# Moving the last block of gate projections of an encoder layer into the steps of scan and attention

**Trace summary.** One profiled execution on the slowest core, in us unless ns is written; L12 is line 12 of the kernel. 1 busy time (PEld: TensorE's weight loads), 2 busy tenths in 40 slices (PEclk: granted clock), 3 DMA queues, 4 the chain that ended last, 5 costly groups with the idle time before them and its releaser, 6 DMA issues.

```text
span 1831.7 us, 23383 instructions
## 1 busy us (share of the span) xinstructions
PE 1714.6 (94%) x9064; PEld 1071.7 (59%) x9064; DVE 710.2 (39%) x1350; ACT 685.7 (37%) x1509; POOL 662.0 (36%) x534
## 2 busy tenths in 40 slices
PE   8999999999999888999889999999999999888987
PEld 5879877786434434343368798777864444343432
DVE  5518788324222212121255187883242122121211
ACT  4565787754111111111145656877541111111110
POOL 6688776884000000000066887768830000000000
PEclk9999999999999999999999999999999999999999
DMA  6444312366999999999934443113669999999996
GB/s 259 179 157 170 139 55 85 138 275 247 398 418 427 428 428 427 427 428 428 393 115 168 161 165 135 64 75 142 272 259 397 427 427 427 428 428 427 427 428 262
DMA packets 40039, 528.51 MB, mean 289 GB/s; under 512 B 4297, under 2 KB 7113, under 8 KB 8177
## 3 DMA queue, kind: packets, MB, share of 16 engines
q1 hardware_dynamic: 39888, 526.89, 70.1%
q0 software_dynamic: 32, 0.02, 0.0%
HBM read 525.82 MB, written 1.06 MB: 288 GB/s over the span
## 4 chain that ended last, share of the span: by engine, by line
PE 76%; DVE 14%; ACT 5%; issue 5%; POOL 0%; DMA 0%; SPq 0%; DVEq 0%; ACTq 0%
PE PS L1102 25%; PE PS L1133 12%; PE PS L740 7%; PE PS L741 7%; PE PS L742 7%; DVE view L1689 5%; PE PS L1066 3%; PE PS L1051 3%; PE PS L1052 2%; DVE view L1685 1%; DVE view L1892 1%; PE PS L926 1%; PE PS L728 1%; DVE view L1960 1%; PE PS L721 1%
## 5 line engine op out<-in xcount | busy, mean ns | idle before, releaser
L2059 POOL TENSOR_TENSOR view<-view,view 128x512 fp32r<-128x512 f32 x448 | 576.0, 1308 | 620.2 <-DVE view L1591 488.4
L1102 PE MATMUL PS<-view,view 128*64 128x512 f32 x2048 | 457.4, 601 | 41.7 <-issue 41.0
L1102 PEld LDWEIGHTS PS<-view,view 128*64 128x64 f32 x2048 | 158.2, 139 | 335.1 <-issue 335.1
L1224 ACT ACTIVATE view<-view 128x512 fp32r<-128x512 f32 x448 | 274.4, 631 | 183.0 <-PE PS L742 173.4
L740 PE MATMUL PS<-view,view 128*128 128x512 f32 x704 | 286.5, 407 | 8.9 <-POOL view L2059 7.5
L741 PE MATMUL PS<-view,view 128*128 128x512 f32 x704 | 276.6, 393 | 0.0
L742 PE MATMUL PS<-view,view 128*128 128x512 f32 x704 | 276.3, 392 | 0.0
L1133 PE MATMUL PS<-view,view 128*64 128x512 f32 x1024 | 226.8, 595 | 0.3
L1952 DVE TENSOR_TENSOR view<-PS,view 128x512 f32<-128x512 f32 x32 | 22.1, 692 | 416.1 <-PE PS L1102 416.1
L740 PEld LDWEIGHTS PS<-view,view 128*128 128x128 f32 x704 | 133.5, 190 | 39.7 <-POOL view L2059 7.1
L742 PEld LDWEIGHTS PS<-view,view 128*128 128x128 f32 x704 | 133.3, 189 | 29.2
(11 more groups left out here) (242 smaller groups left out, 2036.6 us busy)
## 6 DMA issues: line engine op xcount, KB each, us to landing
view<-in_w_exp_gate_dram SPq DMA_DIRECT2D x64, 2048.0 KB, 23.3
view<-in_w_exp_up_dram SPq DMA_DIRECT2D x64, 2048.0 KB, 26.2
view<-in_w_exp_down_dram SPq DMA_DIRECT2D x64, 2048.0 KB, 27.1
view<-in_w_mix_dram SPq DMA_DIRECT2D x56, 2048.0 KB, 7.8
view<-bias_table SPq DMA_DIRECT2D x2, 1536.0 KB, 11.8
view<-in_x_dram SPq DMA_DIRECT2D x1, 1024.0 KB, 5.2
out_dram<-view SPq DMA_DIRECT2D x4, 256.0 KB, 2.6
dtw<-in_w_dt_dram SPq DMA_DIRECT2D x2, 256.0 KB, 17.9
```

The lines of the kernel that those rows point to most:

```text
L1102: ins = pe.matmul(bank(ph, name, j)[e * CAP:(e + 1) * CAP, :], xgT2[h % 2][:, k, at + e * CAP:at + (e + 1) * CAP], slot8[expert_block(j, k ...
L1224: nc.scalar.activation(highs(chunk), weights(slot8, chunk), ACT.Copy).then_inc(*high_ready.up(ph))
L2059: g_.tensor_tensor(weights(low8, chunk), weights(slot8, chunk), highs(chunk), ALU.subtract).then_inc(*low_ready.up(ph))
```

**Timings so far.**

- time, median of 3 runs: 1829.37 us (1827.41 to 1831.82)
- profiled execution, own time: 1833.46 us
- its span in the profile: 1831.7 us
- TensorE matmul (PE) busy: 1714.6 us, 94%
- VectorE (DVE) busy: 710.2 us, 39%
- ScalarE (ACT) busy: 685.7 us, 37%
- GpSimd (POOL) busy: 662.0 us, 36%
- mean traffic of DMA: 289 GB/s

**Computes.**

```python
proj = h @ w_in[i]
q, k, v, z, xbc, dt_raw, gate_a, gate_m = jnp.split(proj, SPLITS, axis=-1)
...
ya = diff_attention(q, k, v, lam, rel_bias)
ya = (rms_norm(ya, attn_head_norm_g[i]) * (1.0 - lam_init)).reshape(b, s, ATTN_WIDTH)
ya = ya @ w_attn_out[i]
ym = ssd_mixer(z, xbc, dt_raw, ...)      # ends in rms_norm(y * silu(z), norm_g)
ym = ym @ w_ssm_out[i]
merged = jax.nn.sigmoid(gate_a) * ya + jax.nn.sigmoid(gate_m) * ym
x = x + (merged @ w_out[i]).astype(x.dtype)
hn = rms_norm(x, norm2_g[i])
x = x + hier_moe(hn, ...)
```

**Modification.**

`feed` gets a fourth block, `ga` 1, and the bounds of the other three move: `v1` in steps -1 to 3, `ga` 0 in 4 to 7, `gm` 0 in 8 to 11, `ga` 1 in 12 to 17. Steps 16 and 17, which had no chunk, get one each. Chunks in steps -1 to 17, before: 2 1 1 2 1 1 2 2 1 2 1 2 1 1 2 1 1 0 0 (24); after: 2 2 1 2 1 2 2 2 2 2 2 2 2 2 1 1 2 1 1 (32). The separate product of `ga` 1 behind the steps goes away, and with it the two groups of four casts that ScalarE had between the squares that follow the steps. The plan of PSUM banks is adapted: the blocks of 512 columns behind the steps take banks 0 to 3 in another order.

```diff
-FEED = (("v1", FB, -1, 5), ("ga", FB + 1, 5, 10), ("gm", FB + 2, 10, ATT))
-REST = (FB + 3) * CHUNKS
+FEED = (("v1", 0, FB, -1, 4), ("ga", 0, FB + 1, 4, 8), ("gm", 0, FB + 2, 8, 12), ("ga", 1, FB + 3, 12, ATT + 2))
+REST = (FB + 4) * CHUNKS
 def feed(i):
-    return [(name, b, k) for name, b, lo, hi in FEED for k in range(CHUNKS) if lo + k * (hi - lo) // CHUNKS == i]
+    return [(name, n, b, k) for name, n, b, lo, hi in FEED for k in range(CHUNKS)
+            if lo + k * (hi - lo) // CHUNKS == i]
...
-    for name, b in (("ga", 2), ("gm", 0)):
-        f += [((name, 1, t), b + t) for t in range(TT)]
+    f += [(("gm", 1, t), 1 + 2 * t) for t in range(TT)]
     f += [(("mT", k), 4 + k % 4) for k in range(XT)]
-    for n, b in ((0, 2), (1, 0)):
-        f += [(("ws", n, t), b + t) for t in range(TT)]
+    for n in range(2):
+        f += [(("ws", n, t), n + 2 * t) for t in range(TT)]
...
@@ TensorE
-                    for name, b, k in feed(i):
-                        part_product(ph, [(name, 0, t) for t in range(TT)], b * CHUNKS + k, k, CHUNKS - 1, hTh, hTl)
+                    for name, n, b, k in feed(i):
+                        part_product(ph, [(name, n, t) for t in range(TT)], b * CHUNKS + k, k, CHUNKS - 1, hTh, hTl)
...
-                product(ph, both("ga", 1), FB + 3, 1, hTh, hTl)
                 pe.wait_ge(*z_done.at(ph, UNITS_SCAN))
...
@@ ScalarE
-                        if k == CHUNKS - 1:
+                        if k == CHUNKS - 1 and n == 0:
...
                 nc.scalar.activation(junk, YA.rearrange("p t d -> p (t d)"), ACT.Square).then_inc(*sumsq.up(ph))
-                cast(ph, REST + 4, 4)
                 act.wait_ge(*rs_in.at(ph, 6))
                 act.wait_ge(*z_done.at(ph, 8))
...
                     nc.scalar.activation(junk, Z[:, t, :], ACT.Square, accum_out=small[:, t:t + 1]
                                          ).then_inc(*sumsq.up(ph))
-                cast(ph, REST + 8, 4)
-
...
                 sigmoid("ga", sga[1])
                 for c in range(CHUNKS):
-                    cast(ph, REST + 12 + c, 1)
+                    cast(ph, REST + 4 + c, 1)
...
@@ GpSimd
                 fed(2 * UNITS_SCAN - 1)
                 finish(UNITS_SCAN - 1)
+                for i in range(ATT, ATT + 2):
+                    fed(i)
                 low(REST + HIGHS, BLOCKS * CHUNKS)
```

More of the change, by code:

```diff
@@ L145, in mixer_fills @@
             f.append((("aT", i - 1), 1))
-        for name, _, k in feed(i):
+        for name, n, _, k in feed(i):
             if k == CHUNKS - 1:
-                f += [((name, 0, t), 2 * t) for t in range(TT)]
+                f += [((name, n, t), 2 * t) for t in range(TT)]
         if q == 0 and i < ATT:
             f.append((("st", j), 3))
-    for name, b in (("ga", 2), ("gm", 0)):
-        f += [((name, 1, t), b + t) for t in range(TT)]
+    f += [(("gm", 1, t), 1 + 2 * t) for t in range(TT)]
     f += [(("mT", k), 4 + k % 4) for k in range(XT)]
-    for n, b in ((0, 2), (1, 0)):
-        f += [(("ws", n, t), b + t) for t in range(TT)]
+    for n in range(2):
+        f += [(("ws", n, t), n + 2 * t) for t in range(TT)]
     f += [(("yT", h), 4 + h % 4) for h in range(HEADS)]
-    for n, b in ((0, 2), (1, 0)):
-        f += [(("wa", n, t), b + t) for t in range(TT)]
+    for n in range(2):
+        f += [(("wa", n, t), n + 2 * t) for t in range(TT)]
     f += [(("gT", k), 4 + k % 4) for k in range(KD)]
-    for n, b in ((0, 2), (1, 0)):
-        f += [(("wo", n, t), b + t) for t in range(TT)]
+    for n in range(2):
+        f += [(("wo", n, t), n + 2 * t) for t in range(TT)]
     f += [(("h2", k), 4 + k % 4) for k in range(KD)]
@@ L1373, in layer @@
                         ins.then_inc(*p_ready.up(ph))
-                    for name, b, k in (() if i else tuple(feed(-1))) + tuple(feed(i)):
+                    for name, n, b, k in (() if i else tuple(feed(-1))) + tuple(feed(i)):
                         cast(ph, b * CHUNKS + k + HIGHS, 1)
-                        if k == CHUNKS - 1:
+                        if k == CHUNKS - 1 and n == 0:
                             for t in range(TT):
@@ L1417, in layer @@
                     nc.scalar.activation(both, both, ACT.Sigmoid).then_inc(*gate_ready.up(ph))
-                cast(ph, REST + 20, 16)
+                cast(ph, REST + 12, 16)
                 for h in range(HEADS):
-                    cast(ph, REST + 36 + h, 1)
+                    cast(ph, REST + 28 + h, 1)
                     high_of(ph, yaTh[:, h, :], ("yT", h), small[:, 12:13])
-                cast(ph, REST + 44, 22)
+                cast(ph, REST + 36, 22)
                 for k in range(KD // 2):
                     high_of(ph, mgTh[:, k, :], ("gT", k))
-                cast(ph, REST + 66, 6)
+                cast(ph, REST + 58, 6)
                 for k in range(KD // 2, KD):
                     high_of(ph, mgTh[:, k, :], ("gT", k))
-                cast(ph, REST + 72, 8)
+                cast(ph, REST + 64, 8)
                 for n in range(2):
@@ L2088, in fed @@
                 def fed(i):
-                    for _, b, k in (() if i else tuple(feed(-1))) + tuple(feed(i)):
+                    for _, _, b, k in (() if i else tuple(feed(-1))) + tuple(feed(i)):
                         low(b * CHUNKS + k + HIGHS, b * CHUNKS + k + HIGHS + 1)
```

**Forecast.** TensorE was taken to bound this part. New loss 9.2 us less old loss 5.8 gave +3.4 us per layer, +6.8 in two: 1836.0 us, slower by 0.36%, range 1829.0 to 1842.5.

**Outcome.** The edit cost 0.51% of the run time.

The changed kernel takes 1837.63 us (median of 6 runs, 1835.12 to 1838.61) beside 1828.39 us for the kernel before (6 runs, 1825.48 to 1831.82): 1.0051 times as long, with a 95% interval of 1.0039 to 1.0063, so 9.2 us slower. In a second set on one chip the two stood at 1836.23 (10 runs) and 1830.73 us (31 runs), a ratio of 1.0029 (1.0016 to 1.0042), 5.5 us.

The account below looks back on a forecast made before the run.

Parts of the forecast that it names:

- That TensorE bounds the steps, and that the moved matmuls fit into them: Scan steps: TensorE bounds this part; all matmuls stay, eight chunks of six, 1.35 us each, move from behind the scan.
- up to 1 us of small waits in the early steps: Early scan steps: extra chunks may cover up to 1 us of small waits; GpSimd and ScalarE have room for them.
- That the gaps in the two tail steps, 16 and 17, go: Tail of the scan: two moved chunks lie in the two tail steps and should cover 1.68 us of TensorE gaps.
- That the block was a cover, and the idle time behind it about 6.7 us: Behind the scan: ScalarE and VectorE's chain takes 12.9 us, TensorE has 6.2 us of work, so idles about 6.7 us.
- That the clock falls behind the long wait and costs 2.5 us: After TensorE's long wait: its clock was expected to fall for 5 us, costing 2.5 us.
- That the kernel before had lost 5.8 us there, which the change takes back: Scan tail and block behind: idle 1.68 + 1.17 us, low clock some 2.5 us and 0.4 us before; 5.8 us per layer.
- The sum: Per layer: new loss 9.2 less old loss 5.8 gives +3.4 us, +6.8 us in two layers, with nothing hiding it.
- The way to the other side: Behind the scan: only 3 to 4 us idle, no clock cost, steps' gaps filled; about 1825 us; chance of faster 0.11.

**Why the prediction was right about the way and sized three terms wrongly.**

The main cause: the moved block had been running while ScalarE and VectorE worked through a chain of their own between the last attention product and the first free PSUM bank of the scan's transposes. Without it TensorE stands still for 8.0 us in each layer, and its clock is at 1.2 GHz when it resumes. That TensorE's own work does not bound the time there is shown by a run with 30 useless matmuls (6.65 us) put ahead of the last gate block in each layer: with 13.3 us more work the kernel took 1831.36 us, 4.9 us less than the changed kernel.

**That TensorE bounds the steps, and that the moved matmuls fit into them.** Right, but the gain was too small in the forecast. Six chunks more stand ahead of the last scan product, 8.2 us at 1.36 us each, and the stretch up to it grew by 5.8 us, from 102.8 to 108.6: a gain of 2.4. TensorE's idle time in it fell by 1.4 us, from 2.15 to 0.75 us (0.5 of the fall is the wait ahead of the last scan product, and 0.7 a wait for the bank that ScalarE frees with its copy into `cbt`, 1.5 us before and 0.7 to 0.8 after); its busy time grew by 7.2 us where six chunks would be 8.2, and that 1.0 us is not laid to any cause. The forecast named up to 1 us of small waits in the early steps and left it out of its sum. Beside the 0.5 us that it did count, 1.9 us per layer were gained.

**That the gaps in the two tail steps, 16 and 17, go.** Right: the waits of 0.5, 0.6 and 0.6 us there are absent after.

**That the block was a cover, and the idle time behind it about 6.7 us.** Right in kind and 1.3 us too small. The chain took 14.3 us from the copy of the last attention product (320.58) to the transposes that waited for it (334.84). The forecast had 12.9, where its own terms add up to 12.8. What TensorE had to do meanwhile took 6.3 us, about as forecast (6.2). The largest thing it missed is ScalarE's last cast in the steps: with four high buffers it has to wait until TensorE is through with the chunk of step 17, 0.94 us, and only then come the squares. The rest is the reading of the accumulator behind each square and the hand-overs between the engines. With the two squares of the gated scan cut to 64 columns the wait fell to 5.1 us and the time by 5.3 us, to 1830.94. The table load in the chain took 1.28 us, and the sigmoid starts 1.30 us after the load's start. The Trainium skill ("ScalarE: Activation LUTs", section "What ACT_TABLE_LOAD costs") gives 1283 ns for the load, with which the trace agrees, and a drain of about 1380 ns beside it; in this trace ScalarE's instruction before it, the reading of the accumulator, ends at 330.91 and the load starts at 330.92, so no such drain is seen, and the measurement decides.

**That the clock falls behind the long wait and costs 2.5 us.** Right, a little too large. In the first layer the granted clock is 0.53 for 3 us after the wait. With the useless matmuls in the wait it stays at 1.00, and from the last scan product to the last of the transposes it takes 27.5 us in place of 28.7 to 29.6: 1.2 to 2.1 us per layer.

**That the kernel before had lost 5.8 us there, which the change takes back.** This is the step that failed. 2.9 of the 5.8 us were idle time in small gaps and 2.9 were clock, read from one profile. Two more traces of the unchanged kernel showed, in the 5 us behind the same gaps, a clock of 0.70 in place of 0.50 in one, and of 1.00 in the other, where the scan part took 133.6 us in place of 135.7. A loss that comes only in some runs is no credit that the change can take in all. The warning stood in the table of times: the profiled execution took 1833.46 us and the median was 1829.37. TensorE's idle time alone, from the first matmul of the steps to the last of the transposes, was 4.5 to 5.3 us per layer in the three traces of before and 8.7 to 8.8 us in the two of the changed kernel. The Trainium skill ("TensorE: Matmul & The Clock Gate", section "Part 1: The HAM clock gate") says that the point at which the clock moves is not tied to the kernel's start and varies between runs; by that rule the same small gaps may bring the clock down in one run and not in the next, and the three traces agree.

**The sum.** +3.4 us per layer had been forecast, from one profile of before. Against that same profile the scan parts of the changed kernel (from the first matmul of the steps, a decay sum, to the last of the transposes) are only 1.6 to 2.5 us longer per layer: the wait and the clock behind it come to 9.2 to 10.1 us, as forecast or a little more, the 5.8 us are taken off, and the 1.9 us gained in the steps, which the sum did not have, come off too. At a full clock the scan part takes 133.6 us before and 136.0 us with the wait filled by useless matmuls, which leave the chain as long as it was (from the first matmul of the steps to the transposes that wait, 126.3 us with them and without them). So without any effect of the clock the change costs 2.4 us per layer; the clock behind the wait adds 1.2 to 2.1, and the clock of the kernel before, 0 to 2.2 us by the run, decides how much of this is seen. By traces the two scan parts together went from 267.2, 270.9 and 271.5 us (before, three traces) to 275.2 and 275.9 us, 3.7 to 8.8 us. Timed, it was 9.2 us in one set and 5.5 us in another. That the forecast 6.8 us lie between these is partly luck: the gain left out and the credit for a clock loss that not every run has pull in opposite directions. Behind the scan parts the experts' parts and the rest of the mixer did not differ by kernel; only the turn from the first layer to the second gave 1.1 to 2.1 us back, where 26 matmuls that keep TensorE busy took 8.69 us before and 7.61 us after, by more of them at 1.2 GHz before.

**The way to the other side.** It needed an idle time of 3 to 4 us and a clock that stays up. Neither came. A kernel with four of the eight chunks left behind the steps had an idle time of 3.5 us there, but lost 2.7 us to waits in steps 14 and 16, 1.6 of it in step 14, which had been left without a chunk, and took 1834.14 us beside 1830.73 for before.

What stays open: whether the shorter turn of the layers comes of the change or of where the clock's spells happen to fall; why the clock falls in one run of the kernel before and not in the next at equal gaps; where the rest of the 4.9 us went that the useless matmuls saved, of which the scan parts show 3.1 and 3.8 us beside the two traces of the changed kernel; why the two timed sets differ by 3.7 us, of which the 10 us spread of the kernel before (1823.21 to 1833.73) is the likely but not the proven reason; and what a version would take that keeps the new steps and lets the transposes' high and low parts go ahead of the squares, which was not tried.

**What to carry to other kernels.**

Before moving independent work of the bounding engine forward into a stretch with small gaps, ask what it was hiding where it stood: add up the serial chain of the other engines from the last event that starts it to the first event that the bounding engine needs, and compare it with what is left to do in between. Here 4.4 us of waits in the first layer's scan part became 9.1. Take a clock penalty seen in one profile as a chance and not as a cost, above all when the profiled execution is slower than the median.

**What the runs showed of the hardware that was not expected.**

- 13.3 us of useless TensorE work, put into the two long waits of the changed kernel, made it 4.9 us faster and its times far more even: 10 runs within 1.6 us, where the kernel before spread over 10.5 us (31 runs) and the changed one over 5 us (10 runs).
- Behind the same gaps on TensorE (4.32 us busy of 6) the granted clock of the next 5 us was 0.50, 0.70 and 1.00, in three runs of one kernel. Such a low spell was worth 2.0 to 2.5 us between the last scan product and the first transpose: 19.3 to 19.8 us with it and 17.3 without.
